# Down weights loaded in one 16 KB run a partition, gate and up columns read as strided pairs

## What was changed

The load of the down weights takes rows `4p .. 4p+3` to partition `p`, one contiguous run of 16 KB, in place of rows `2p, 2p+1` and `256+2p, 256+2p+1`, two runs of 8 KB. To match, half `f` of the gate and up products takes the hidden features `4m + 2f + i` (`m` from 0 to 127, `i` 0 or 1) in place of 256 adjoining ones: the moving operand is read as pairs of fp32 with a step of four.

```diff
             def expert_load(layer, part, ex, dst, landing):
 
                 w = {"gate": e_gate, "up": e_up, "down": e_down}[part][layer, ex].rearrange("o a b -> (o a) b")
-                if part == "down":
-                    sp.dma_start(dst.rearrange("p (a m) -> p a m", a=2), w.rearrange("(a p c) n -> p a (c n)", a=2, c=FC // 2)).then_inc(landing, 16)
-                else:
-                    sp.dma_start(dst, w.rearrange("(p k) n -> p (k n)", k=KC)).then_inc(landing, 16)
+                sp.dma_start(dst, w.rearrange("(p k) n -> p (k n)", k=FC if part == "down" else KC)).then_inc(landing, 16)
...
                     for f in range(2):
-                        w = pair_w[:, :, k * FE + f * FE // 2:k * FE + (f + 1) * FE // 2]
-                        last = mm(ps[f * C:(f + 1) * C, 2 + b, :].rearrange("p (g n) -> p g n", g=2), x, w, start=(k == 0), stop=(k == KC - 1))
+                        w = pair_w[:, :, k * FE:(k + 1) * FE].rearrange("p g (m q i) -> p g q m i", q=2, i=2)[:, :, f]
+                        last = mm(ps[f * C:(f + 1) * C, 2 + b, :].rearrange("p (g m i) -> p g m i", g=2, i=2), x, w, start=(k == 0), stop=(k == KC - 1))
                 return last
```

## The computation

```python
def run_block(args):
    xb, e = args
    return (jax.nn.silu(xb @ w_gate[e]) * (xb @ w_up[e])) @ w_down[e]
```

## Baseline

| | |
|---|---|
| time, median of 3 runs | 1699.93 us |
| profiled execution, its own time | 1701.21 us |
| its span | 1699.3 us |
| mean granted TensorE clock | 0.926 of full speed |
| TensorE matmul busy | 1373.1 us (81%) |
| TensorE weight load busy | 769.8 us (45%) |
| VectorE / ScalarE / GpSimd busy | 383.7 / 344.8 / 218.2 us |
| DMA moved | 472.55 MB in 68531 packets, mean 278 GB/s |

### Profiler output for the unedited kernel

The page is one execution under the profiler, slowest core; times in us unless marked ns, Lnnn a source line. Parts: engine busy times, 40 slices in busy tenths (PEclk is TensorE's granted clock), DMA queues, the critical chain, the costliest instruction groups (busy, mean ns, idle before and its releaser), DMA issues. The chain is left out here.

```text
span 1699.3 us, 17863 instructions
## 1 busy us (share of the span) xinstructions
PE 1373.1 (81%) x6689; PEld 769.8 (45%) x6689; DVE 383.7 (23%) x721; ACT 344.8 (20%) x662; POOL 218.2 (13%) x380
## 2 busy tenths in 40 slices
PE   5999986987888888774999878895987887878782
PEld 5999762322223222233667755774332222322230
DVE  3434322000000000005422477623000000000003
ACT  5122320100000000005544354421100000000001
POOL 2000001111111111101000032101111111111101
PEclk9999987999989999996999989996999999998996
DMA  9020334999999999975112200316699999999994
GB/s 345 27 100 14 160 154 188 405 424 423 423 425 424 424 422 425 423 311 204 50 54 96 99 1 1 142 45 267 282 425 425 423 424 425 424 423 421 422 392 162
DMA packets 68531, 472.55 MB, mean 278 GB/s; under 512 B 10528, under 2 KB 10604, under 8 KB 35712
## 3 DMA queue, kind: packets, MB, share of 16 engines
q1 hardware_dynamic: 54096, 441.48, 63.0%
q0 software_dynamic: 14384, 30.36, 4.8%
HBM read 465.17 MB, written 23.13 MB: 287 GB/s over the span
## 5 line engine op out<-in xcount | busy, mean ns | idle before, releaser
L913 PE MATMUL ps<-ring,act 128*64 128x512 f32 x1984 | 481.4, 641 | 113.6 <-DMA ring<-in_e_up 105.4
L913 PEld LDWEIGHTS ps<-ring,act 128*64 128x64 f32 x1984 | 156.6, 147 | 436.2 <-issue 436.1
L880 PE MATMUL ps<-parts 128*128 128x512 f32 (+1 forms) x1104 | 269.5, 403 | 7.2 <-DVE parts L1168 6.6
L934 PE MATMUL ps<-ring,act 128*64 128x512 f32 x992 | 226.5, 597 | 34.3 <-ACT act L727 34.3
L1351 DVE TENSOR_TENSOR act<-act,ps 128x256 f32<-128x256 f32 x64 | 27.0, 421 | 902.8 <-ACT act L725 902.8
L880 PEld LDWEIGHTS ps<-parts 128*128 128x128 f32 (+1 forms) x1104 | 196.5, 180 | 69.9 <-issue 6.8
L725 ACT ACTIVATE act<-ps 128x256 f32<-128x256 f32 x64 | 24.6, 385 | 606.1 <-PE ps L913 606.1
L866 PE MATMUL ps<-parts 128*128 128x264 f32 x1152 | 143.5, 286 | 4.5 <-DVE parts L1163 2.9
L866 PEld LDWEIGHTS ps<-parts 128*128 128x128 f32 x1152 | 142.2, 190 | 5.5 <-issue 5.5
L934 PEld LDWEIGHTS ps<-ring,act 128*64 128x64 f32 x992 | 78.4, 136 | 139.7 <-issue 139.7
L553 POOL COPY dst_now<-dst_row 128x1 uint32 (+1 forms) x64 | 11.7, 183 | 721.6 <-ACT act L734 721.6
(11 more groups left out here) (162 smaller groups left out, 871.1 us busy)
## 6 DMA issues: line engine op xcount, KB each, us to landing
ring<-in_e_gate SPq DMA_DIRECT2D x62, 2048.0 KB, 18.5
ring<-in_e_up SPq DMA_DIRECT2D x62, 2048.0 KB, 22.8
ring<-in_e_down SPq DMA_DIRECT2D x62, 2048.0 KB, 21.8
ring<-in_a_w_in SPq DMA_DIRECT2D x6, 2048.0 KB, 20.8
ring<-in_w_kv SPq DMA_DIRECT2D x4, 2048.0 KB, 14.5
arena<-expert_rows POOLq DMA_DIRECT2D x16, 512.0 KB, 7.4
ring<-in_a_w_out SPq DMA_DIRECT2D x2, 2048.0 KB, 8.2
arena<-in_e_up SPq DMA_DIRECT2D x2, 2048.0 KB, 12.4
```

The source lines that it names most:

```text
L880: last = mm(bank, x[:, k, :], w[:, k, :], start=(k == 0 and i == 0), stop=(k == KC - 1 and i == 2))
L913: last = mm(ps[f * C:(f + 1) * C, 2 + b, :].rearrange("p (g n) -> p g n", g=2), x, w, start=(k == 0), stop=(k == KC - 1))
L934: last = mm(ps[o * C:(o + 1) * C, 6 + b, :], hT[:, b, (2 * c + a) * C:(2 * c + a + 1) * C], w[:, f * D + o * DH:f * D + (o + 1) * DH], sta ...
```

## Timing with the edit

New time over old: 0.998, so close to no change.

The changed kernel takes 1697.8 us (median of 20 runs, 1694.16 to 1699.93) against 1701.03 us before (median of 20): a ratio of 0.998, 95% interval 0.9972 to 0.9989. The forecast was 1698 us.

What follows compares the result with a forecast made beforehand. The prediction took the DMA engines to bound both expert stages: of at most 9 us from fewer packets it took 2 us off, with slower strided reads hidden by TensorE's slack, giving 1698 us, range 1686 to 1712.

Steps and rivals of the forecast that it cites:

- The bound: In both layers' expert stages the DMA engines set the pace, share 1.01 at 424 GB/s; TensorE busy 78.35 us of 100.
- a packet's fixed cost: In the down loads, each packet saved gives at most 18 ns, from 95 ns against 77 ns a packet and engine.
- the bound of 9 us: Most that 64 down loads can gain: 8 packets fewer on each engine, at 18 ns each.
- the cut from 9 to 2: For the down loads' packets, only 2 us taken off, since start-up explains part of the fixed cost.
- The strided reads: In gate and up products, reading 8-byte pieces every 16 bytes; a slowdown up to about 40% would be hidden by slack.
- some 3 us of slack an expert: In the expert stages, TensorE's chain of about 12.8 us against a DMA period of 15.8 us.
- The way to the slow side: In gate and up products, pairs at half rate: +254 us over 62 experts, 1952 us; slower by over 0.5% had chance 0.17.
- half-rate streaming: Pairs read at half rate turn an expert's gate and up products from 7.09 us into 14.2.
- the chain of an expert: From gate and up start to down products' end: about 12.8 us, 19.9 at half rate, some 4.1 over the DMA period.
- the DMA period of 15.8 us: Time of one expert's loads, from gate issues at 1334.16 and 1365.75, two experts apart.
- The hint that the prediction took from the transposes: Strides are cheap on TensorE: transposes reading every fourth column take 313 ns, those reading every second 320.

## Looking back

### Why the prediction was right, and which term was mis-sized

**What made the kernel faster.** The expert stages are bounded by the DMA engines, and the change takes 8192 packets out of them: 60339 in place of 68531 for the same 472.55 MB. With the load alone changed, and the moving columns read as before (the down rows then meet other hidden features than their own), the kernel took 1693.5 us against 1699.34, ratio 0.9959 (0.9943 to 0.9974), at 426 GB/s in the expert stages in place of 424. With the same 16 KB left adjoining in memory but cut in two packets, the gain was gone: ratio 1.001 (0.9995 to 1.0026), 424 GB/s. Two kernels with 84915 packets each, made so in different ways and at different addresses, both fell to 420 GB/s. The count of packets is the cause, not the addresses.

**The bound.** The prediction said that DMA sets the pace of the expert stages and that TensorE has slack. This held: the DMA share is 1.01 before and after in the window from 1370 to 1470 us. TensorE's gate and up products were busy for 13.2 us more (481.4 to 494.6), and the time that they stood idle for weights fell by 18.4: the longer products filled part of it, and the faster loads took away the rest.

**The term that was mis-sized.** The prediction said that a packet's fixed cost is at most 18 ns, from 345 GB/s in the first slice of the kernel, and took 2 us off for 512 packets on each engine, which is 4 ns each. Kernels with more packets showed 9 to 10 ns: with the down loads in four packets of 4 KB a partition the kernel took 1707.85 us, ratio 1.0043, and with all expert loads in two packets of 8 KB 1710.98 us, ratio 1.0061. By the ratios the latter is 13.8 us over the change, for 1536 more packets on each engine. So the term is 4.6 to 5.1 us, more than twice what was taken, still below the bound of 9 us. The bound held; the cut from 9 to 2 had no row behind it, only the thought that start-up lay in that slice. The trace of the kernel before could have taken the start-up out. From 22 to 41 us, still in those loads of 2 KB packets, it has (us, busy us of each engine, granted clock, DMA share, GB/s)

```profile
22.00:41.00 19.00, 14.65 (x106) 14.20 (x105) 8.26 (x13) 5.91 (x8) 0.00 (x0) 1.00 1.05 387
```

At 387 GB/s a packet of 2 KB takes 84.7 ns of its engine, where 2 KB take 77.3 at the 424 GB/s of the expert stages. Those stages have a packet for every 12 KB of weights, so by an estimate from these two rates a packet costs 7.4 x 6/5 = 8.9 ns, close to what the runs measured.

The Trainium skill, "DMA: Bandwidth & Descriptors", section "Why small descriptors are slow (HBM only)", gives about 3 cycles of overhead a packet and 32 bytes of descriptor; with that page's 850 MHz, 1.2 ns a cycle, and 32 bytes in each, this makes, as an estimate, 3 x 1.2 + 1.2 = 5 ns. The runs measured nearly twice that, at packets of 4 to 16 KB, and the measurement decides.

**The strided reads.** The prediction had them cost nothing: some 3 us of slack an expert would hide up to 40% more time. They do cost TensorE time, 7.42 us for an expert's gate and up products at full clock where it was 7.09, or 612 ns a record where it was 592. The slack was smaller than said, since it was read from one expert at full clock: 113.6 us of idle time ahead of these products over 62 experts is 1.8 us an expert, a quarter of 7.09, and an expert whose products took 10.08 us, partly at the lower clock level, had none. It was still enough in the saturated stretches. Not all products lie there: the first two of a layer stand ahead of the first loop load, which is issued at their end. The total came to 1697.8 us, on the forecast of 1698. This is in part luck: a gain sized too small met a cost that was left out. How large that cost is stays open. The strided reads alone, on the load of before, gave a ratio of 0.9996 (0.9984 to 1.0008), so at most 1.4 us; the change gained 2.6 us less than the load alone by the medians, 3.6 by the ratios, and those two intervals overlap a little (0.9972 to 0.9989 and 0.9943 to 0.9974). Within the two expert stages of single profiled executions, the strided reads lengthened them from 963.8 to 964.4 us on the load of before, and from 958.7 to 959.8 on the load of the change. That is 0.6 and 1.1 us; the rest of the distance between the change and the load alone lies mostly in stretches where the two kernels run the same instructions.

**The way to the slow side.** The prediction named half-rate streaming, 7.09 us becoming 14.2, with +254 us. With pairs it did not come. With the same columns read as single elements 16 bytes apart it came: 14.60 us for an expert's products in place of 7.42, and 2007.79 us against 1700.35. The mechanism was right, and the chain of an expert too, 20.03 us where 19.9 was said. The price was 307 us and not 254, because the DMA period of 15.8 us had been read from one pair of experts. Over the loop of a layer the gate loads are issued 15.3 us apart on average in the kernel before, and the first three gaps are only 12.6; 4.7 us for each of 62 experts make about 290 of the 307.

The hint that the prediction took from the transposes, 313 ns for every fourth column and 320 for every second, had no transpose of adjoining columns beside it. In the kernel with the down loads in four, where the hidden values are turned from adjoining columns, they took 286 ns and their weight loads 140 in place of 206. So the step of two was not free there, and it was read as the stationary operand: the rows said nothing of a moving operand of 512 columns. The Trainium skill, "SBUF — State Buffer", section "Door 1: The DMA port swizzle (why `[64,N]` ≈ `[32,N]`)", says that full bandwidth needs at least two accesses to the same 16-byte line. By that rule pairs stream at full rate and single elements do not, and the traces of the gate and up products agree, but for the 5% that pairs still cost.

### What to carry to other kernels

Where the DMA share reads 1 over a long stretch, count packets as well as bytes: here each packet cost about 9 ns on its engine even at 8 and 16 KB, so that halving the packets of a third of the traffic gave 0.5% of the stages' rate and some 5 us of 1700. What the layout asks in return from the engine with slack is safe only up to that slack, which is read over a whole stage and not from one expert. The edge can be sharp: at full clock, fp32 moving columns in pairs with a step of four took 5% more time than adjoining ones (7.42 against 7.09 us), single elements with that step 106% more (14.60). Size a small term from a bound and the nearest rows, in a window that holds nothing else, and do not cut it down by feel.

### What the runs showed of the hardware that was not expected

- The pairs cost something at the upper clock level only. There two products start every 0.43 us with adjoining columns and every 0.45 with pairs; in stretches at the lower level they start every 0.85 us with either, and the longest records are 1116 and 1117 ns.
- Within one kernel the time goes along with the mean granted clock: the changed kernel's executions at 0.934 took 1694.3 to 1694.8 us, those at 0.930 1697.7 to 1699.9. Which causes which isn't shown, and between kernels it does not hold: with the load alone the clock was 0.926 to 0.928 and the time 1692.8 to 1695.2 us. Both levels show up from expert to expert (products of 7.42 and 9.03 us in the changed kernel's timeline). This spread of 5.8 us is larger than the effect of the change.
- The kernel with single elements was granted 1.00 in all five windows of 100 us inside its expert stages, with TensorE busy for 95 to 96% of them, where the kernel before, busy for 78 to 84%, was granted 0.91 to 0.97.
